# A hybrid decoder layer with routed experts: the order of the work between the router and the first expert

## The chip, the cores and the metric

The kernel runs on one core of a Trainium2 chip. The metric is the device time of one execution in microseconds. It is one program with its own queue of instructions for each engine: PE (TensorE), DVE (VectorE), ACT (ScalarE), POOL (GpSimd) and SP (SyncE, which issues nearly all loads). The engines run side by side and wait for each other by semaphores, written by hand.

## The reference

One decoder layer, applied to 256 prompt rows and 8 sample rows of 1024 values, all in fp32: a conditioned norm, a projection, window attention and an RWKV mixer side by side, an output projection, and then a mixture of 32 experts of which each row uses four. The change is in the last part:

```python
h2 = rms_norm(x, lw['norm2'], NORM_EPS) * (1.0 + sc2) + sh2      # sc2, sh2, gt2: from the conditioning vector c
logits = (h2 @ w_router + b_router)
top_v, top_i = lax.top_k(logits, 4)
gates = jax.nn.softmax(top_v, axis=-1)
# for each expert e, over the rows that chose it:
u = xe @ w1[e] + b1[e]
u_glu = jnp.minimum(u[:, :1024], 7.0)
u_lin = jnp.clip(u[:, 1024:], -7.0, 7.0)
y = (u_glu * jax.nn.sigmoid(1.702 * u_glu) * (u_lin + 1.0)) @ w2[e] + b2[e]
# y is weighted with the row's gate and summed over its four experts
x = x + gt2 * y
```

Each expert has 12 MB of weights (w1 8 MB, w2 4 MB); all 32 are used, so 403 MB are read.

## The kernel before

**Weights.** SP loads all weights in one order, in pieces of 2 MB, into six ring slots, two slots in the arena and a ninth made of two free stretches. An expert is six chunks: 0 to 3 of w1, 4 and 5 of w2. Chunk n of the first four experts (n from 0 to 23, expert n // 6) is issued by `first_load(n)`, in the order 0, 3, 6, 7, 2, 1, 8, 4, 5 and then 9, 10, 11 and so on. Each load first waits until the slot's last content has been used. Slots 4 and 5 hold the last two pieces of the conditioning weights, `mod10` and `mod11` (for the second gate, gt2), so chunk 4 waits for the end of `gate2(10, ...)` on TensorE and chunk 5 for the end of `gate2(11, ...)`. Chunk 9 waits until the first expert has used its chunk 0 (`w1_used`), 10 to 12 for its chunks 1 to 3, chunks 13 and 14 for the halves of its second product (`y2_done`). SP works through these waits one after the other. From the fifth expert on a loop does the same over eight slots.

**From the router to the first expert.** VectorE takes the top four of 32 logits of each row and makes `MSK` (which experts a row chose). TensorE counts by triangular products over `MSK` (lines 1467 to 1470) the position of each row within its expert (`POSM` on VectorE), and how many rounds of 56 prompt rows the fullest expert needs (one is usual). Each expert has 64 columns: 8 for the samples, which go through all experts, and 56 for prompt rows. VectorE turns positions into a one-hot matrix `OH` (`gather_slots`, line 2086), and TensorE gathers the normed rows `XR` by products with it (`gather`, line 1477) into a PSUM bank; ScalarE copies it out (`XGR`, line 817), and TensorE transposes it (`gather_transposed`, line 1484). To the transposed rows VectorE adds `SHX` (line 2114): the sample rows themselves in the sample columns, and in the other 56 the shift sh2 of the prompt. `SHX` comes from TensorE products of the sample rows with a constant (line 1511), copied by ScalarE (line 808). The sum, `XG`, is the stationary operand of the first product.

**Gates.** ScalarE takes Exp of the logits (line 810), VectorE the softmax over the four (lines 2107 to 2110) and writes the gates as a table `GTE` (line 2111), which TensorE transposes (`scatter_transposed`, line 1490) and ScalarE copies to `GT`; a product (line 1523) moves the samples' gates into `GATE`. `GT` with the constant row of b2 is the first use of `combine`, which adds gate times expert row to the accumulator `YA`. The second gate gt2 comes from `gate2(10)` and `gate2(11)`, whose rows ScalarE copies (`ML`, line 815) and TensorE transposes (line 1519). VectorE adds the bias, fills two broadcast tables and raises `gate2_ready` (lines 2126 to 2129), for which `combine` and ScalarE's loop wait.

**An expert** on TensorE: `first_product` (line 1548, four chunks of 16 products, `w1_used` after each), `combine` of the expert before (line 1503), transposes of the result (line 1557), gather and transposes for the next expert, `second_product` (line 1569, two chunks). The optional `before_last` of `first_product` runs a function between the third and the fourth chunk; before the change only the last two experts use it. The other engines' part of an expert stands in loops; VectorE first reads the round count.

**The order around the change** is the order in which each engine's instructions are written; nothing plans it at run time. On TensorE:

```python
gate2(10, range(KD)); gate2(11, range(4))
# positions: lines 1467 to 1470, after msk_ready
gate2(11, range(4, KD))
# shift: line 1511, after h2s_ready (the samples' rows, VectorE line 2074)
gather()              # after oh_ready
gather_transposed()   # after xr_evac (ScalarE line 817)
# tables: ML's transposes, scatter_transposed(GTE, TILES), line 1523
# read of the round count, then the experts
```

ScalarE's order is: rows of `XR` (line 804), the copy of `SHX`, Exp, the copy of `ML`, the copy of `XGR`. VectorE's order is: logits, top four, `MSK`, the samples' rows in four steps (line 2074), `POSM`, `OH`, the round count (lines 2097 to 2104), the gates and `GTE`, the sum `XG`, the tables.

Of the kernel before, what the change touches and what calls it, by code (L numbers as in the profile page):

```python
# [18 lines left out]
P = 128  # L19
D = 1024  # L20
KD = D // P
NP, NS = 256, 8
# [8 lines left out]
NE, FE, C = 32, 1024, 64  # L31
# [23 lines left out]
K_COLS = K_SH + C  # L55
# [12 lines left out]
def constants():  # L68

    c = np.zeros((P, K_COLS), np.float32)  # L70
    p = np.arange(P)[:, None]
    m = np.arange(P)[None, :]
    c[:, K_ID:K_ID + P] = p == m
    c[:, K_II:K_II + P] = p % 64 == m % 64
    c[:, K_BO:K_BO + P] = p // 64 == m // 64
    c[:, K_ONE:K_ONE + P] = 1.0
    c[:, K_US:K_US + P] = p < m
    s, t = p % 64, np.arange(64)[None, :]
    c[:, K_M2:K_M2 + 64] = t > s
    c[:, K_M2 + 64:K_M2 + 128] = t >= s  # L80
    for i, b in enumerate(LEVELS):
        c[:, K_LV + 64 * i:K_LV + 64 * i + 64] = (t // b % 2 == 1) & (s // b == t // b - 1)
    slot = np.arange(2 * C) % C
    c[:, K_IO:K_IO + 2 * C] = np.where(slot < NS, -1e6, slot + 1)
    c[:, K_IE:K_IE + NE] = np.arange(NE)
    dist = WINDOW - np.arange(KEYS)
    half = NE // 2
    far = half + (np.log(np.maximum(dist, 1).astype(np.float32) / half) / np.log(128 / half) * half).astype(np.int32)
    bucket = np.where(dist < half, dist, np.minimum(far, NE - 1))
    c[:, K_HM:K_HM + 4] = (p % 2 == np.arange(4) // 2) & (p // 64 == np.arange(4) % 2)  # L90
    c[:, K_SL:K_SL + 32] = (p % 8 // 2 == np.arange(32) // 8) & (p // 8 % 8 == np.arange(32) % 8)
    c[:, K_HH:K_HH + HQ] = p % 8 == np.arange(HQ)
    c[:, K_BB:K_BB + NS] = p // 8 == np.arange(NS)
    c[:, K_S4:K_S4 + NE] = p % NE == np.arange(NE)
    c[:NS, K_SH:K_SH + NS] = np.eye(NS)
    c[NS, K_SH:K_SH + C] = 1.0
    c[:NE, K_OB:K_OB + KEYS] = np.arange(NE)[:, None] == bucket[None, :]
    return c
# [26 lines left out]
def build(nc, io):  # L125
    with ExitStack() as ctx:
# [443 lines left out]
        def _(act):  # L570
# [236 lines left out]
            act.wait_ge(sem["pos_done"], 2)  # L807
            act.copy(SHX, ps[:, 1, :]).then_inc(sem["sqrt_done"], 1)
            act.wait_ge(sem["top_ready"], 1)
            act.activation(RNK[:, :, :], LG[:, :, :], ACT.Exp).then_inc(sem["top_exp"], 1)  # L810
            act.wait_ge(sem["ld_b2"], 32)
# [4 lines left out]
            act.wait_ge(sem["xr_done"], 1)  # L816
            act.copy(XGR, ps[:, 0, :]).then_inc(sem["xr_evac"], 1)
# [47 lines left out]
        def _(pe):  # L865
# [599 lines left out]
            gate2(11, range(4))  # L1465
# [5 lines left out]
            gate2(11, range(4, KD))  # L1471

            def gather():

                for n in range(2):
                    for s in range(2):
                        last = mm(ps[64 * s:64 * s + 64, 0, :], OH[:, n, :], XR[:, n, s * 512:s * 512 + 512],  # L1477
                                  start=(n == 0), stop=(n == 1))
                last.then_inc(sem["xr_done"], 1)
# [27 lines left out]
            pe.wait_ge(sem["h2r_evac"], 4)  # L1507
            pe.wait_ge(sem["h2s_ready"], 1)
            for b in range(KD):
                lo = b % 2 * 512 + b // 2 * P  # L1510
                last = mm(ps[:, 1, b * C:b * C + C], XR[0:NS + 1, 2, lo:lo + P], cst[0:NS + 1, K_SH:K_SH + C], start=True, stop=True)
            last.then_inc(sem["pos_done"], 1)
            pe.wait_ge(sem["oh_ready"], 1)
            gather()
            pe.wait_ge(sem["xr_evac"], 1)
            gather_transposed()
            pe.wait_ge(sem["a_evac"], a_end("mod11"))
            for j in range(2):
                last = tr(ps[:, 7, 2 * P + j * P:3 * P + j * P], ML[:, j * P:j * P + P], ID)
            last.then_inc(sem["a_done"], 1)  # L1520
            pe.wait_ge(sem["gte_ready"], 1)
            scatter_transposed(GTE, TILES)
            mm(ps[:, 4, 256:256 + NE], II[0:NS, :], RNK[0:NS, 2, :], start=True, stop=True).then_inc(sem["pos_done"], 1)
# [58 lines left out]
            def expert(j, h, gate=False):  # L1582
# [3 lines left out]
                first_product(j, h, gate_rows if gate else None)  # L1586
# [68 lines left out]
        def _(dve):  # L1655
# [413 lines left out]
            dve.wait_ge(sem["h2r_done"], 3)  # L2069
            for s in range(2):  # L2070
                for b in range(2):
                    lo = b * 2 * P
                    rows_of_x = XR[0:NS, 2, s * 512 + lo:s * 512 + lo + 2 * P].rearrange("t (j p) -> t j p", j=2)
                    last = v.scalar_tensor_tensor(out=rows_of_x, in0=ps[0:NS, 6 - s, lo:lo + 2 * P].rearrange("t (p j) -> t j p", j=2),
                                                  scalar=st[0:NS, 72:73], in1=rows_of_x, op0=ALU.mult, op1=ALU.add)
            last.then_inc(sem["h2s_ready"], 1)

            dve.wait_ge(sem["pos_done"], 1)
# [16 lines left out]
            gather_slots(slice(0, 1)).then_inc(sem["oh_ready"], 1)  # L2095

# [8 lines left out]

            dve.wait_ge(sem["top_exp"], 1)
# [5 lines left out]
            dve.wait_ge(sem["sqrt_done"], 3)  # L2112
            dve.wait_ge(sem["xg_done"], 1)
            v.tensor_tensor(XGf, ps[:, 5, :], SHX, ALU.add).then_inc(sem["xg_evac"], 1)
# [142 lines left out]
```

## Time and profile before

| | |
|---|---|
| time of the runs, median of 3 | 1280.71 us (1279.18 to 1281.91) |
| profiled execution: its own time, as the span from first to last instruction | 1276.6 us |
| mean granted clock of TensorE | 0.995 of full speed |
| busy: PE / DVE / ACT / POOL | 94% / 36% / 22% / 4% of the span |
| read from HBM | 463.94 MB, 367 GB/s over the span |
| chain that ended last | PE 66%, DMA 27%, ACT 3%, DVE 2% |

All stretches below are microseconds from the span's start. Busy TensorE includes matmuls that overlap; DMA is the mean busy share of the 16 DMA engines. In a timeline, a row gives start, length, engine, line, operation, tiles, form and count, and in brackets how long the engine was idle before it and what released it; consecutive instructions of one line are one row. SPq is the instruction of SP that issues a load.

### The profile page before, as it was taken

The numbers are of one execution on the slowest core, as the hardware profiler recorded it, in microseconds if no ns is written. First come the engines' busy times: TensorE is split into PE (matmuls) and PEld (weight loads), VectorE is DVE, ScalarE is ACT, GpSimd is POOL, SyncE is SP. The second block draws the span as 40 slices with busy tenths as digits, with TensorE's granted clock in tenths as the row PEclk, the third lists the DMA queues.
The fourth block names the chain that finished last, engine by engine and source line by source line (L and its number), as shares of the span: only waits on it lengthen the run. The fifth ranks groups of instructions, "written<-read, shape, count | busy, mean of one in ns | idle before, by whom it ended". The sixth has DMA issues, their size and how long they took to land.

```text
span 1276.6 us, 20795 instructions
## 1 busy us (share of the span) xinstructions
PE 1206.0 (94%) x8260; PEld 595.1 (47%) x8260; DVE 455.5 (36%) x1033; ACT 282.1 (22%) x525; POOL 53.2 (4%) x67
## 2 busy tenths in 40 slices
PE   7999999999999999999999999999998999999998
PEld 5887678788733333333333333333333333333333
DVE  3155756564442223322223333222222223332232
ACT  2013641120222112222122221121111122221211
POOL 0010624000000000000000000000000000000000
PEclk9999999999999999999999999999999999999999
DMA  9976331378699999999999999999999999999995
GB/s 362 367 275 245 116 105 70 102 256 317 248 394 422 421 429 427 428 426 429 429 428 428 428 429 429 430 428 428 428 428 430 429 429 428 428 428 428 428 428 236
DMA packets 56960, 467.24 MB, mean 366 GB/s; under 512 B 5197, under 2 KB 7505, under 8 KB 31802
## 3 DMA queue, kind: packets, MB, share of 16 engines
q1 hardware_dynamic: 54698, 461.10, 87.1%
q0 software_dynamic: 1664, 5.20, 1.5%
q8 instruction: 44, 0.72, 0.2%
q10 hardware_dynamic: 544, 0.13, 0.0%
q14 instruction: 10, 0.08, 0.0%
HBM read 463.94 MB, written 5.09 MB: 367 GB/s over the span
## 4 chain that ended last, share of the span: by engine, by line
PE 66%; DMA 27%; ACT 3%; DVE 2%; issue 1%; SPq 0%; POOL 0%; DVEq 0%; ACTq 0%
PE ps L1548 21%; DMA arena<-in_w 13%; DMA ring<-in_w 13%; PE ps L1569 12%; PE ps L965 5%; PE ps L1503 4%; PE ps L1477 3%; PE ps L955 2%; PE ps L1424 2%; PE ps L1392 2%; PE ps L1557 2%; PE ps L973 1%; PE ps L1484 1%; ACT PH L834 1%; PE ps L934 1%
## 5 line engine op out<-in xcount | busy, mean ns | idle before, releaser
L1548 PE MATMUL ps<-ring,PH 128*64 128x512 f32 x1536 | 340.9, 594 | 22.3 <-DMA ring<-in_w 22.1
L2140 DVE TENSOR_TENSOR SQ<-ps,SQ 128x528 f32<-128x528 f32 x124 | 79.1, 700 | 592.6 <-PE ps L1503 592.6
L1548 PEld LDWEIGHTS ps<-ring,PH 128*64 128x64 f32 x1536 | 108.3, 137 | 248.2 <-issue 200.4
L1569 PE MATMUL ps<-ring,PH 128*64 128x512 f32 x768 | 170.1, 595 | 0.3 <-DVE PH L2153 0.3
L829 ACT COPY PH<-ps 128x512 f32<-128x512 f32 x62 | 33.3, 589 | 393.2 <-PE ps L1548 393.2
L1548 PE MATMUL ps<-arena,PH 128*64 128x512 f32 x504 | 112.2, 594 | 8.2 <-DMA arena<-in_w 8.2
L1569 PEld LDWEIGHTS ps<-ring,PH 128*64 128x64 f32 x768 | 53.5, 137 | 99.9 <-issue 99.9
L1548 PEld LDWEIGHTS ps<-arena,PH 128*64 128x64 f32 x504 | 35.3, 137 | 83.3 <-issue 66.2
L1503 PE MATMUL ps<-PH 64*128 64x264 f32 x496 | 71.7, 408 | 0.0
L965 PE MATMUL ps<-PH,ring 128*128 128x264 f32 x304 | 69.3, 388 | 0.2 <-issue 0.2
L965 PEld LDWEIGHTS ps<-PH,ring 128*128 128x128 f32 x304 | 57.3, 190 | 10.7 <-issue 1.1
L1477 PE MATMUL ps<-XR,PH 128*64 128x512 f32 x256 | 62.0, 605 | 0.0
L1503 PEld LDWEIGHTS ps<-PH 64*128 64x128 f32 x496 | 42.5, 185 | 41.4 <-issue 25.1
L840 ACT COPY PH<-ps 128x512 f32<-128x512 f32 x31 | 18.2, 587 | 192.6 <-PE ps L1569 192.6
L955 PE MATMUL ps<-PH,ring 128*128 128x264 f32 x208 | 56.7, 414 | 0.1
L1569 PE MATMUL ps<-arena,PH 128*64 128x512 f32 x248 | 55.0, 596 | 0.0
L955 PEld LDWEIGHTS ps<-PH,ring 128*128 128x128 f32 x208 | 38.4, 196 | 8.4 <-issue 1.4
L829 ACT ACT_TABLE_LOAD x30 | 38.5, 1283 | 4.1 <-DVE RS L2129 3.6
L832 ACT ACT_TABLE_LOAD x30 | 38.5, 1283 | 0.5
L1557 PE MATMUL ps<-cst,PH 128*128 128x128 f32 x256 | 35.0, 280 | 0.7 <-ACT PH L853 0.7
L1484 PE MATMUL ps<-cst,PH 128*128 128x128 f32 x128 | 20.9, 286 | 13.0 <-ACT PH L834 11.9
L1557 PEld LDWEIGHTS ps<-cst,PH 128*128 128x128 f32 x256 | 27.4, 141 | 12.3 <-issue 10.7
(475 smaller groups left out, 1101.7 us busy)
## 6 DMA issues: line engine op xcount, KB each, us to landing
ring<-in_w SPq DMA_DIRECT2D x144, 2048.0 KB, 31.5
arena<-in_w SPq DMA_DIRECT2D x46, 2048.0 KB, 31.5
ring<-in_w_mod SPq DMA_DIRECT2D x12, 2048.0 KB, 15.4
ring<-in_w_in SPq DMA_DIRECT2D x8, 2048.0 KB, 11.6
ring<-in_w_o SPq DMA_DIRECT2D x2, 2048.0 KB, 11.0
ring<-in_w_in SPq DMA_DIRECT2D x2, 1024.0 KB, 18.0
ring<-in_w_pa SPq DMA_DIRECT2D x1, 2048.0 KB, 8.6
ring<-in_w_pb SPq DMA_DIRECT2D x1, 2048.0 KB, 9.3
```

What stands on the lines that cost most here:

```text
L829: act.copy(UR[:, h, :].rearrange("p (f r) -> p f r", f=4), ps[:, 2 + h, :].rearrange("p (r f) -> p f r", f=4)).then_inc(sem["ur_evac"], 1)
L832: act.activation(US_, UG, ACT.Sigmoid, scale=1.702).then_inc(sem["us_ready"], 1)
L955: last = mm(ps[:, GATE_BANK[b], 0:T], w[:, k, s * P:s * P + P], HT[:, k, :], start=(k == 0), stop=(k == KD - 1))
L965: last = mm(bank[:, 0:T], w[:, k, s * P:s * P + P], HT[:, k, :], start=(k == 0), stop=(k == KD - 1))
L1392: last = mm(ps[:, k % 4, 0:T], w[:, i, k * P:k * P + P], (OA, OT)[q][:, i, :], start=(i == 0), stop=(i == 3))
L1477: last = mm(ps[64 * s:64 * s + 64, 0, :], OH[:, n, :], XR[:, n, s * 512:s * 512 + 512], start=(n == 0), stop=(n == 1))
L1484: last = tr(ps[:, 5, k * P:k * P + P], XGR[:, k * P:k * P + P], ID)
L1503: last = mm(ps[:, bank + s, 0:T], YS[64 * s:64 * s + 64, p * P:p * P + P], GT[64 * s:64 * s + 64, :], start=True, stop=True)
L1548: last = mm(ps[64 * lin:64 * lin + 64, 2 + hh, :], XG[:, k % 4, k // 4, :], slot_row(slot, c, k % 2, lin * FE + hh * 512), start=(k == 0), ...
L1557: last = tr(ps[:, 2 + hh, f * P:f * P + P], UR[:, hh, f * P:f * P + P], ID)
L1569: last = mm(ps[64 * hh:64 * hh + 64, 4, :], AC[:, f, :], slot_row(slot, c, f % 4, hh * 512), start=(f == 0), stop=(f == NF - 1))
L2140: v.tensor_tensor(YA[:, p::4, :], ps[:, bank:bank + 2, 0:T], YA[:, p::4, :], ALU.add).then_inc(sem["comb_used"], 1)
```

## The change

On TensorE the positions come after the last step of `gate2(10)`, without the first four steps of `gate2(11)` in between; two steps of `gate2(11)` follow them, then the gather, then the shift, then the gather's transposes, and then the other six steps of `gate2(11)`. The shift's products have 9 columns instead of 64 (8 samples and one for the prompt), and ScalarE's copy spreads the ninth over 56 columns, in two copies instead of one. The transposes of `ML` and of `GTE` and the product of line 1523 become a function, `first_tables`, that runs in the first expert between its third and fourth chunk. On ScalarE Exp comes first, then the copy of `XGR`, then the shift's. On VectorE the samples' rows are done in two halves, one ahead of the positions and one behind `OH`, and the sum `XG` comes ahead of the gates. The constant table is 55 columns shorter.

```diff
-K_COLS = K_SH + C
+K_COLS = K_SH + NS + 1
...
-            act.wait_ge(sem["pos_done"], 2)
-            act.copy(SHX, ps[:, 1, :]).then_inc(sem["sqrt_done"], 1)
             act.wait_ge(sem["top_ready"], 1)
             act.activation(RNK[:, :, :], LG[:, :, :], ACT.Exp).then_inc(sem["top_exp"], 1)
+            act.wait_ge(sem["xr_done"], 1)
+            act.copy(XGR, ps[:, 0, :]).then_inc(sem["xr_evac"], 1)
+            act.wait_ge(sem["pos_done"], 2)
+            shift = SHX.rearrange("p (b c) -> p b c", c=C)
+            columns = ps[:, 1, 0:16 * KD].rearrange("p (b c) -> p b c", c=16)
+            act.copy(shift[:, :, 0:NS], columns[:, :, 0:NS])
+            act.copy(shift[:, :, NS:C], columns[:, :, NS:NS + 1].broadcast_to([P, KD, CP])).then_inc(sem["sqrt_done"], 1)
...
             act.wait_ge(sem["a_done"], a_end("mod11"))
             act.copy(ML, ps[:, 7, 0:2 * P]).then_inc(sem["a_evac"], 2)
-            act.wait_ge(sem["xr_done"], 1)
-            act.copy(XGR, ps[:, 0, :]).then_inc(sem["xr_evac"], 1)
...
             gate2(10, range(KD))
-            gate2(11, range(4))
             pe.wait_ge(sem["msk_ready"], 1)
...
-            gate2(11, range(4, KD))
+            gate2(11, range(2))
...
             pe.wait_ge(sem["h2r_evac"], 4)
+            pe.wait_ge(sem["oh_ready"], 1)
+            gather()
             pe.wait_ge(sem["h2s_ready"], 1)
             for b in range(KD):
                 lo = b % 2 * 512 + b // 2 * P
-                last = mm(ps[:, 1, b * C:b * C + C], XR[0:NS + 1, 2, lo:lo + P], cst[0:NS + 1, K_SH:K_SH + C], start=True, stop=True)
+                last = mm(ps[:, 1, 16 * b:16 * b + NS + 1], XR[0:NS + 1, 2, lo:lo + P], cst[0:NS + 1, K_SH:K_SH + NS + 1],
+                          start=True, stop=True)
             last.then_inc(sem["pos_done"], 1)
-            pe.wait_ge(sem["oh_ready"], 1)
-            gather()
             pe.wait_ge(sem["xr_evac"], 1)
             gather_transposed()
-            pe.wait_ge(sem["a_evac"], a_end("mod11"))
-            for j in range(2):
-                last = tr(ps[:, 7, 2 * P + j * P:3 * P + j * P], ML[:, j * P:j * P + P], ID)
-            last.then_inc(sem["a_done"], 1)
-            pe.wait_ge(sem["gte_ready"], 1)
-            scatter_transposed(GTE, TILES)
-            mm(ps[:, 4, 256:256 + NE], II[0:NS, :], RNK[0:NS, 2, :], start=True, stop=True).then_inc(sem["pos_done"], 1)
+            gate2(11, range(2, KD))
+
+            def first_tables():
+
+                pe.wait_ge(sem["a_evac"], a_end("mod11"))
+                for j in range(2):
+                    last = tr(ps[:, 7, 2 * P + j * P:3 * P + j * P], ML[:, j * P:j * P + P], ID)
+                last.then_inc(sem["a_done"], 1)
+                pe.wait_ge(sem["gte_ready"], 1)
+                pe.wait_ge(sem["sqrt_done"], 3)
+                scatter_transposed(GTE, TILES)
+                mm(ps[:, 4, 256:256 + NE], II[0:NS, :], RNK[0:NS, 2, :], start=True, stop=True).then_inc(sem["pos_done"], 1)
...
-                first_product(j, h, gate_rows if gate else None)
+                first_product(j, h, gate_rows if gate else first_tables if j is None and h == 0 else None)
...
-            dve.wait_ge(sem["h2r_done"], 3)
-            for s in range(2):
+            def sample_rows(s):
...
+            dve.wait_ge(sem["h2r_done"], 3)
+            sample_rows(0)
             dve.wait_ge(sem["pos_done"], 1)
...
             gather_slots(slice(0, 1)).then_inc(sem["oh_ready"], 1)
+            sample_rows(1).then_inc(sem["h2s_ready"], 1)
...
+            dve.wait_ge(sem["sqrt_done"], 3)
+            dve.wait_ge(sem["xg_done"], 1)
+            v.tensor_tensor(XGf, ps[:, 5, :], SHX, ALU.add).then_inc(sem["xg_evac"], 1)
             dve.wait_ge(sem["top_exp"], 1)
...
-            dve.wait_ge(sem["sqrt_done"], 3)
-            dve.wait_ge(sem["xg_done"], 1)
-            v.tensor_tensor(XGf, ps[:, 5, :], SHX, ALU.add).then_inc(sem["xg_evac"], 1)
             v.memset(GATE[:, 2, :], 0.0)
```

## Rows read from the trace of the kernel before

**Rows 1.** The page's row of DMA in 40 slices of 31.9 us.
```profile
DMA  9976331378699999999999999999999999999995
```

**Rows 2.** The chain that ended last, in order of time: start, length, what.
```profile
690.15 34.46 DMA arena<-in_w
```

**Rows 3.** The table of stretches, all engines; last columns granted clock, DMA share, GB/s.
```profile
338.50:341.00 2.50, 1.90 (x22) 1.43 (x22) 0.72 (x5) 2.11 (x3) 0.00 (x0) 1.00 0.92 249
341.00:359.00 18.00, 16.69 (x199) 11.30 (x201) 12.39 (x52) 6.13 (x12) 2.00 (x1) 0.91 1.01 427
359.00:363.00 4.00, 4.00 (x22) 1.69 (x20) 0.80 (x3) 1.28 (x1) 0.00 (x0) 1.00 0.78 240
...
380.00:388.00 8.00, 8.00 (x40) 2.61 (x38) 0.00 (x0) 1.87 (x2) 0.00 (x0) 1.00 0.94 358
...
690.00:1240.00 550.00, 512.57 (x2526) 188.11 (x2528) 163.53 (x406) 108.41 (x168) 0.00 (x0) 1.00 1.01 428
```

**Rows 4.** Timeline of SP: the issues of chunks 1, 5, 9 and 13.
```profile
337.74 0.33 SPq L421 DMA_DIRECT2D ring<-in_w  x1
...
348.88 0.33 SPq L421 DMA_DIRECT2D ring<-in_w  x1
...
359.23 0.33 SPq L421 DMA_DIRECT2D ring<-in_w  x1
...
379.60 0.33 SPq L421 DMA_DIRECT2D ring<-in_w  x1
```

**Rows 5.** Timeline of TensorE (PE) from the norm to the first product.
```profile
339.68 0.38 PE L1440 MATMUL ps<-cst,arena 128*128 128x1 f32 x2
...
342.91 3.89 PE L1458 MATMUL ps<-ring,cT 128*32 128x128 f32 x96
...
346.73 0.43 PE L1467 MATMUL ps<-PH,cst 128*128 128x64 f32 x2
...
347.74 1.08 PE L1458 MATMUL ps<-ring,cT 128*32 128x128 f32 x32
...
348.75 1.99 PE L1511 MATMUL ps<-cst,XR 9*128 9x64 f32 x16
...
350.68 1.94 PE L1477 MATMUL ps<-XR,PH 128*64 128x512 f32 x8
...
353.76 0.66 PE L1484 MATMUL ps<-cst,PH 128*128 128x128 f32 x4 [1.15 <-ACT PH L817]
...
355.55 13.95 PE L1548 MATMUL ps<-ring,PH 128*64 128x512 f32 x64 [0.15 <-issue]
```

**Rows 6.** Timeline of VectorE (DVE), the same stretch and the first expert's start.
```profile
345.35 1.64 DVE L2074 SCALAR_TENSOR_TENSOR XR<-ps,st,XR 8x256 f32<-8x256 f32 x4
...
347.85 0.23 DVE L2079 SCALAR_TENSOR_TENSOR PH<-ps,PH 128x64 f32<-128x64 f32 x1 [0.86 <-PE ps L1470]
...
354.56 0.69 DVE L2114 TENSOR_TENSOR PH<-ps,cst 128x512 f32<-128x512 f32 x1
...
357.64 0.19 DVE L2122 COPY PH<-ps 128x32 f32<-128x32 f32 x1
...
361.34 0.28 DVE L2086 TENSOR_TENSOR PH<-cst,PH 128x128 f32<-128x128 f32 x1
```

**Rows 7.** Timeline of ScalarE (ACT), the same stretch.
```profile
350.78 0.59 ACT L808 COPY cst<-ps 128x512 f32<-128x512 f32 x1 [6.33 <-PE ps L1511]
351.38 1.28 ACT L810 ACT_TABLE_LOAD   x1
352.68 0.28 ACT L810 ACTIVATE PH<-PH 128x96 f32<-128x96 f32 x1
```

**Rows 8.** Timeline of TensorE in the last expert, between its third and fourth chunk.
```profile
1252.22 0.44 PE L1490 MATMUL ps<-cst,PH 128*128 128x128 f32 x2
1252.59 1.49 PE L1630 MATMUL ps<-cst,XT 128*8 128x128 f32 x16
1254.00 3.65 PE L1548 MATMUL ps<-ring,PH 128*64 128x512 f32 x16
```

**Rows 9.** Stretches of line 1458 alone: PE, PEld, granted clock, DMA share, GB/s.
```profile
342.90:345.10 2.20, 2.19 (x44) 1.99 (x48) 0.50 0.98 410
```

More of the change, by code:

```diff
@@ L95, in constants @@
     c[:NS, K_SH:K_SH + NS] = np.eye(NS)
-    c[NS, K_SH:K_SH + C] = 1.0
+    c[NS, K_SH:K_SH + NS + 1] = 1.0
     c[:NE, K_OB:K_OB + KEYS] = np.arange(NE)[:, None] == bucket[None, :]
@@ L2073, in _ @@
                     rows_of_x = XR[0:NS, 2, s * 512 + lo:s * 512 + lo + 2 * P].rearrange("t (j p) -> t j p", j=2)
-                    last = v.scalar_tensor_tensor(out=rows_of_x, in0=ps[0:NS, 6 - s, lo:lo + 2 * P].rearrange("t (p j) -> t j p", j=2),
-                                                  scalar=st[0:NS, 72:73], in1=rows_of_x, op0=ALU.mult, op1=ALU.add)
-            last.then_inc(sem["h2s_ready"], 1)
+                    ins = v.scalar_tensor_tensor(out=rows_of_x, in0=ps[0:NS, 6 - s, lo:lo + 2 * P].rearrange("t (p j) -> t j p", j=2),
+                                                 scalar=st[0:NS, 72:73], in1=rows_of_x, op0=ALU.mult, op1=ALU.add)
+                return ins
+            dve.wait_ge(sem["h2r_done"], 3)
+            sample_rows(0)
             dve.wait_ge(sem["pos_done"], 1)
```

## The prediction

> **What bounds the kernel now.** The page comes first: its DMA row reads 9 in all slices from the twelfth to the last but one, and has holes before [rows 1]. The chain of waits then says what that means for the end: up to 690 us TensorE's own products follow each other, and from there on each turn of the chain holds some 34 us of waiting for expert weights, ring and arena in turn, until the last expert [rows 2]. So the end is the end of the weight stream plus a fixed tail, and a saving counts only if the stream has fewer holes. The table of stretches shows where they are [rows 3]: 427 to 428 GB/s is the full rate; between 359 and 363 us the core moves 240, between 380 and 388 us 358, and after that it stays full (428 from 690 to 1240). The holes cost (428-240)/428 x 4 = 1.76 us and (428-358)/428 x 8 = 1.31 us, together 3.07 us. No change of the order inside the routing can give more, since the loads issued before 346 us don't move.
>
> The queue's issues explain both holes [rows 4]. The chunk for slot 5 (last second-gate weights before it) is issued at 348.88; the next, chunk 9, needs the first expert's first chunk used, 359.23, and by then the queue is empty; chunk 13 needs its first half of the second product, 379.60, and again the queue is empty. A load into an empty queue is not at full rate at once: chunk 1 is issued at 337.74, and from 338.5 to 341 the core moved 249 GB/s [rows 3], i.e. 1.46 us worth of full rate, so it counts as if it began at 341-1.46 = 339.54, 1.80 us after its issue. Four chunks from there (2 MB each, 4.9 us at 428) end at 359.14, where the first hole begins. Chunk 9 counts from 359.23+1.80 = 361.03, four chunks more end at 380.6, and chunk 13 counts from 381.40. (The second hole measures 1.31 us where this gives 0.8, so 1.80 is a lower bound of that delay and 2.3 an upper one.)
>
> What sets chunk 9 is the start of the first product, 355.55. Backwards from it on TensorE and VectorE [rows 5, 6]: gathered rows plus shift at 354.56, the gather's transposes at 353.76, after TensorE had waited 1.15 us for ScalarE's copy. ScalarE was late because the shift's copy came first, then the load of Exp's table, 1.28 us [rows 7], Exp itself and two copies.
>
> **The change step by step.** Times are in the profiled execution.
>
> Positions: 96 gate instructions stand before them now, 64 after the change [rows 5]. 32 of that kind take 1.08 us, of which some 0.2 at the end lie under the next instruction, so the positions start 0.87 earlier, at 345.87 instead of 346.73, and VectorE gets them at 346.98 instead of 347.85 [rows 6]. VectorE must be free then: its sample-row steps, 1.64 us for four from 345.35, are now two (end 346.2). The slots are ready at 346.98+0.26+0.28 = 347.5. The other two sample steps follow to 348.3 under the gather; without that cover they would cost 0.8 us.
>
> Gather first: 347.60, and 1.94 us [rows 5] make 349.54. ScalarE is idle by then, as Exp and its table now run behind its row copies; the idle 6.33 us in front of L808 [rows 7] cover them (uncovered: 1.28+0.28). So the copy of the gathered rows (0.59, the shape of L808) ends at 350.16.
>
> Shift: 16 products start at 349.45. They take 64 columns now and 9 after the change, but the weights stay 9x128. The one-column products of L1440 still stand 0.11 us apart (two in 0.38, one in 0.27) and those of L1511 also 0.11 ((1.99-0.27)/15) [rows 5], so I take the old price, 1.9 us, as the upper bound, and 1.7 as the lower; they end at 351.3, past the copy, and the transposes (0.66) at 352.0. The Trainium skill's page TensorE: Matmul & The Clock Gate (section "Wait — 56ns, not 53.3ns?") has another floor: about 25 ns from start to start however few the columns. By that the 16 products would take an estimated 0.4 us; the rows with one column don't bear it out, and it is a rival below.
>
> ScalarE's shift copy becomes two. No row shows that pair; between 0.59 (one copy of 512) and 0.87 (0.59 and 0.28, a step of 96 columns) [rows 7] I take 0.7, as the two together have the 512 columns of the one: 352.1. VectorE's sum (0.69 at L2114) ends at 352.85, under the next step.
>
> Second-gate steps: 48 of these instructions (twelve groups; eight took 1.08) follow the transposes: 351.9 to 353.4. This stands on the path to the first product and, at once, on that to slot 5: its load goes out at 353.5, not at 348.88. Behind that wait in SP's queue stands only chunk 9, due at 357.3, so nothing else is held; POOL's clearing of the accumulators follows the first sum and is 2.4 us earlier.
>
> First product: 353.6 instead of 355.55, 1.95 us earlier, and so are the issues of chunks 9 to 11. (The read of the round count is issued by TensorE's sequencer while the 48 run; bounds 0 to 0.9 us of it uncovered, and I take 0.1.)
>
> Tables in the first expert: seven weight loads (2+3 transposes, one product in two) now stand between its third and fourth chunk. The nearest rows are the same kind of insertion in the last expert: 18 from 1252.22 to 1254.00 [rows 8], 0.1 us each; seven with the hand-over come to 0.7 to 1.2, taken 0.9. So chunk 12 and the second product gain only 1.95-0.9 = 1.05 us, and chunk 13 goes out at 378.55. What hangs on the tables: they end near 364.9; VectorE from L2122 to its slots takes 3.98 us [rows 6], so until 369.0, while the combination begins at 369.50-1.05 = 368.45. Making the first of its four blocks covers most of that half microsecond; beyond it each microsecond costs one. The gates and the gate tables' fill, now behind VectorE's sum, are less than the 357.64-352.96 = 4.7 us that lie today between Exp and L2122 [rows 6, 7]; they end near 357, eight microseconds ahead of their use.
>
> The constants get 55 columns shorter, 28 KB, 0.07 us of a load far ahead: nothing.
>
> **The sum.** New hole at slot 5: the queue now ends at 359.14-4.9 = 354.24, the load counts from 353.5+1.80 = 355.3: 1.06 us (1.6 with 2.3). It ends at 360.2; chunk 9, issued at 357.3, follows without a hole, and that of 359 is gone. Four chunks end at 379.8; chunk 13 counts from 378.55+1.80 = 380.35 instead of 381.40. From there all is as before, 1.05 us earlier: span 1276.6 to 1275.5. The median of the runs lies 4.1 us above this span; with the same distance, 1280.71-1.05 = 1279.7. A later slot 5 alone changes little, as the hole before 13 shrinks by it: up to 0.5 us. With the bounds of the parts (start 1.6 to 2.2 us earlier, tables 0.7 to 1.2) the gain is 0.4 to 1.5 us, 1279.2 to 1280.3.
>
> **Rivals.**
> *Both holes close.* If slot 5's load still meets a full queue, all 3.07 us come back: 1277.6. It needs the second-gate steps done near 352 and chunk 13 near 378; the order on TensorE, back to back from 347.6, speaks against it.
> *The narrow shift gets cheap.* With 16 products at a price by columns, TensorE waits for the copy instead (350.2), everything behind is 1.15 us earlier, slot 5 is at 352.35 and its hole gone (352.35+1.80 is before 354.24); five chunks end at 378.7, and chunk 13 counts from 377.4+1.80 = 379.2: 2.2 us, 1278.5. Against it stand the one-column rows.
> *Nothing moves.* The tables cost more, or the round count is uncovered, 1 us in all: 1280.7.
> *The clock falls: slower.* The granted clock was 0.50 from 342.9 to 345.1, after TensorE had had little but the one-column products of L1440; the gate steps then ran 44 in 2.20 us [rows 9], against 32 in 1.08 at full clock [rows 5]. The change lengthens a thin stretch: nine-column products, transposes. If the clock fell to 1.2 GHz from the gather on for as long as it did then (0.91 over 18 us [rows 3], so some 3.3 us at half), half of that, 1.7 us, would be lost: first product at 355.3, and with the tables chunk 13 at 380.25, 0.65 us later than before, 1281.4; it decides once it costs over 1.05 us. Against it: the kernel before has a thin stretch too, from the gather's end at 352.6 to 355.5, and 0.91 leaves no room for a second fall. The page TensorE: Matmul & The Clock Gate of the Trainium skill (section "What's actually happening") says that the slow state is the default and activity lifts it; the trace agrees (0.50 after the stretch of L1440).
>
> **Chances.** Forecast 0.64; both holes 0.09; cheap shift 0.05; nothing moves 0.09; clock 0.13. A change of this kernel under 0.2% (2.6 us) can't be told from none. Faster by more needs the first rival or a lucky pair of medians: 0.12; slower by more needs the clock twice: 0.04; the rest, 0.84, is same. The runs before spread over 2.7 us, so the range is 1278.1 to 1281.3: it holds the forecast, the cheap shift and nothing moves, and most of the clock.
>
> **What would show it.** Right: slot 5's issue near 353.5 and a dip in GB/s at 354 to 356; no dip at 359; the first product at 353.6; Exp's table load before 347; L1511 still 1.7 to 2.0 us; chunk 13 near 378.6 with a small dip. Wrong: slot 5 before 352, L1511 under 1 us, a granted clock of 0.50 between 347 and 356, or VectorE's slots in the first expert holding the combination back.

## The result, and the profile of the kernel after

The changed kernel takes 1275.32 us (median of 22 runs, 1272.48 to 1279.38), the kernel before on the same chip 1279.18 (22 runs, 1275.33 to 1283.28). The ratio is 0.9976, interval 0.9967 to 0.9986: 3.1 us less, 1.8 to 4.2. The forecast was 1.05 less, 1279.7, in a range from 1278.1 to 1281.3, so the measured time lies 2.8 us below the range. The profiled execution of the changed kernel has a span of 1273.4 us.

Its routing came 1.51 us later for a reason ahead of the change: chunk 1 was issued at 339.25 instead of 337.74 [rows 4]. (Two more executions of the two kernels issued it at 336.44 and 337.81, so it varies without an edit.) So all comparisons below count from chunk 1. The timeline of SP has the same issues as [rows 4], with chunk 4's (347.41) ahead of chunk 5's:

```profile
339.25 0.33 SPq L421 DMA_DIRECT2D ring<-in_w  x1
...
347.41 0.33 SPq L421 DMA_DIRECT2D ring<-in_w  x1
...
354.99 0.33 SPq L421 DMA_DIRECT2D ring<-in_w  x1
...
358.79 0.33 SPq L421 DMA_DIRECT2D ring<-in_w  x1
...
380.29 0.33 SPq L421 DMA_DIRECT2D ring<-in_w  x1
```

Chunk 5 now goes out 15.74 us after chunk 1 (11.14 before), chunk 9 19.54 (21.49) and chunk 13 41.04 (41.86): 0.82 us earlier where the forecast had 1.05. The table of stretches answers to [rows 3]:

```profile
342.50:355.50 13.00, 12.67 (x178) 9.29 (x180) 8.71 (x40) 5.80 (x11) 0.99 (x1) 0.87 1.01 430
355.50:358.50 3.00, 3.00 (x16) 1.22 (x14) 1.45 (x7) 0.00 (x0) 0.87 (x1) 1.00 0.77 251
358.50:380.00 21.50, 21.18 (x111) 8.98 (x109) 10.25 (x30) 5.92 (x10) 0.00 (x0) 1.00 1.01 429
380.00:384.00 4.00, 4.00 (x22) 1.36 (x20) 0.11 (x1) 0.27 (x1) 0.00 (x0) 1.00 0.96 352
```

The holes are now (430-251)/430 x 3 = 1.25 us behind slot 5's late load and (430-352)/430 x 4 = 0.73 us at chunk 13, together 1.98 instead of 3.07. That is 1.1 us less, what the forecast promised, and about a third of what was measured.

The rest shows only behind the routing. From chunk 13's issue to the end of the span the kernel before takes 1276.6-379.60 = 897.0 us and the changed one 1273.4-380.29 = 893.1. No instruction there was edited. The transfers from 520 to 1240 us, in the kernel before:

```profile
DMA packets 21169, 308.30 MB, mean 428 GB/s; under 512 B 2352, under 2 KB 2352, under 8 KB 2352
```

The same line of the changed kernel:

```profile
DMA packets 21235, 309.26 MB, mean 430 GB/s; under 512 B 2359, under 2 KB 2359, under 8 KB 2359
```

In equal time the changed kernel moves 0.96 MB more, 0.31%, with the queue full in both. Over the 890 us in which the stream sets the end that is 2.8 us. The packet records agree: from the first packet of the fifth expert's first chunk to the last packet of all the stream takes 826.7 us before and 823.9 after. The other 1.1 of the 3.9 us are the smaller hole behind chunk 13, and what varies between executions: the kernel before, profiled a second time (below), takes 895.8 instead of 897.0. The weights are the same 403 MB in the same pieces; something makes the transfers a little faster.

The timeline of TensorE answers to [rows 5]:

```profile
347.27 0.43 PE L1469 MATMUL ps<-PH,cst 128*128 128x64 f32 x2
...
349.08 1.94 PE L1479 MATMUL ps<-XR,PH 128*64 128x512 f32 x8 [0.16 <-DVE PH L2098]
350.95 1.95 PE L1515 MATMUL ps<-cst,XR 9*128 9x9 f32 x16
352.83 0.66 PE L1486 MATMUL ps<-cst,PH 128*128 128x128 f32 x4
353.41 1.52 PE L1461 MATMUL ps<-ring,cT 128*32 128x128 f32 x48
355.10 10.52 PE L1557 MATMUL ps<-ring,PH 128*64 128x512 f32 x48 [0.17 <-issue]
365.55 0.44 PE L1526 MATMUL ps<-cst,RS 128*128 128x128 f32 x2
...
366.54 3.65 PE L1557 MATMUL ps<-ring,PH 128*64 128x512 f32 x16
```

From the gather on TensorE runs back to back; the wait of 1.15 us for ScalarE is gone. The shift's 16 instructions (eight products, two instructions each) take 1.95 us with 9 columns, 1.99 with 64. ScalarE, answering to [rows 7]: Exp's table is loaded 3.6 us ahead of the copy of the gathered rows, and the shift's copy is the pair L814, L815, 0.65 us together.

```profile
346.17 1.28 ACT L808 ACT_TABLE_LOAD   x1
347.46 0.28 ACT L808 ACTIVATE PH<-PH 128x96 f32<-128x96 f32 x1
351.06 0.59 ACT L810 COPY PH<-ps 128x512 f32<-128x512 f32 x1 [3.31 <-PE ps L1479]
352.93 0.21 ACT L814 COPY cst<-ps 128x64 f32<-128x64 f32 x1 [1.29 <-PE ps L1515]
353.04 0.54 ACT L815 COPY cst<-ps 128x448 f32<-128x448 f32 x1
```

### The profile page after: what moved, and what is told of

It reads as the page before. It is cut to its first block, busy times and chain, and to the rows that moved or that the text cites. A ratio compares the mean times of both kernels' runs of the same rounds, so it can differ in the third digit from the quotient of the medians.

```text
span 1273.4 us, 20796 instructions
## 1 busy us (share of the span) xinstructions
PE 1208.5 (95%) x8260; PEld 598.2 (47%) x8260; DVE 455.1 (36%) x1033; ACT 283.3 (22%) x526; POOL 53.0 (4%) x67
## 4 chain that ended last, share of the span: by engine, by line
PE 67%; DMA 27%; ACT 2%; DVE 2%; issue 1%; SPq 0%; DVEq 0%
PE ps L1557 21%; DMA ring<-in_w 13%; DMA arena<-in_w 13%; PE ps L1578 12%; PE ps L968 5%; PE ps L1505 4%; PE ps L958 3%; PE ps L1479 3%; PE ps L1427 2%; PE ps L1395 2%; PE ps L1566 2%; PE ps L976 1%; PE ps L1486 1%; ACT PH L837 1%; PE ps L937 1%
## 5 line engine op out<-in xcount | busy, mean ns | idle before, releaser
L1557 PEld LDWEIGHTS ps<-arena,PH 128*64 128x64 f32 x504 | 35.4, 137 | 82.5 <-issue 66.1
L1566 PE MATMUL ps<-cst,PH 128*128 128x128 f32 x256 | 35.0, 280 | 0.7 <-ACT PH L856 0.7
L1578 PEld LDWEIGHTS ps<-arena,PH 128*64 128x64 f32 x248 | 17.0, 137 | 32.3 <-issue 32.3
```

Of the source, the lines that this page charges most:

```text
L1557: last = mm(ps[64 * lin:64 * lin + 64, 2 + hh, :], XG[:, k % 4, k // 4, :], slot_row(slot, c, k % 2, lin * FE + hh * 512), start=(k == 0), ...
L1566: last = tr(ps[:, 2 + hh, f * P:f * P + P], UR[:, hh, f * P:f * P + P], ID)
L1578: last = mm(ps[64 * hh:64 * hh + 64, 4, :], AC[:, f, :], slot_row(slot, c, f % 4, hh * 512), start=(f == 0), stop=(f == NF - 1))
```

## The experiments

**What the tensors' addresses are.** The tensors in SBUF follow each other in the order of their declarations, each rounded up to 32 bytes. In every partition the ring (98,304 bytes, slots 0 to 5) starts at 16512, the constants `cst` at 114816, then come `PH` and the arena (slots 6 and 7). With 1589 columns `cst` takes 6368 bytes, so `PH` starts at 121184 and the arena at 150752; with 1534 columns it takes 6144, and they start at 120960 and 150528. So the shorter table moved all that lies behind it by 224 bytes.

In each run below "MB" is what the core moved from 520 to 1240 us. It has two levels, 308.3 and 309.3, in every kernel but the last. Over 720 us these are 428.2 and 429.6 GB/s; the expectations call them 428.4 and 429.8. Chunk 13 is counted from chunk 1. A "fall" is a stretch of a few microseconds in the routing in which TensorE's granted clock is 0.50, half of full speed.

**Routing or layout?** Four kernels, the first two edited by one line, the others unedited.

```diff
-K_COLS = K_SH + C              # before_plus32
+K_COLS = K_SH + C + 8
-K_COLS = K_SH + NS + 1         # after_plus32
+K_COLS = K_SH + NS + 1 + 8
```

> The kernel before with 8 unused columns more in the constant table, so that every tensor allocated behind it lies 32 bytes higher and the arena starts at a multiple of 64 bytes, as it does after the change. Theory A (the part of the gain that the routing does not explain comes from where the shorter table puts the arena): the weight stream from 520 to 1240 us rises from 428.4 GB/s to about 429.7, and the time falls by 2 to 3 us against the kernel before, with the issues of chunks 5, 9 and 13 at their old distance from chunk 1. Theory B (the routing's order is all, and the two profiles differ in rate by chance): rate and time stay as before, within 1 us.

> The changed kernel with 8 unused columns more in the constant table: the arena lies 32 bytes higher and starts 32 bytes off a multiple of 64, as in the kernel before. Theory A: the stream falls back to about 428.4 GB/s, and only the routing's 0.8 to 1.1 us remain of the gain against the kernel before. Theory B: the gain stays at about 3 us.

> The changed kernel once more, in the same set of runs. Both theories: about 3 us under the kernel before. Theory A: the stream again near 429.7 GB/s from 520 to 1240 us. Theory B: the rate may be anywhere between 428 and 430.

> The kernel before once more, for a second profile of it. Theory A: the stream again near 428.4 GB/s from 520 to 1240 us. Theory B: the rate may be anywhere between 428 and 430.

| | median, us | ratio to before | interval | MB |
|---|---|---|---|---|
| old order, table 8 columns longer | 1275.36 | 0.9971 | 0.9952 to 0.9989 | 309.31 |
| new order, table 8 columns longer | 1278.10 | 0.999 | 0.9975 to 1.0005 | 308.34 |
| the changed kernel again | 1275.07 | 0.9967 | 0.9951 to 0.9983 | 309.32 |
| the kernel before again (one run) | 1274.38 | | | 308.29 |

The transfers from 520 to 1240 us, first of the old and then of the new order with 8 more columns:

```profile
DMA packets 21234, 309.31 MB, mean 430 GB/s; under 512 B 2355, under 2 KB 2355, under 8 KB 2355
```

```profile
DMA packets 21171, 308.34 MB, mean 428 GB/s; under 512 B 2351, under 2 KB 2351, under 8 KB 2351
```

Eight unused columns give the old order what the change gave, and take it from the new one. The new order alone is worth 0.1%, not told from zero, which fits the 1.1 us of the holes. (The single run of the kernel before was one without a fall: chunk 13 at 40.34 instead of 41.86, span 1272.6.)

**Which tensor?** The first of these puts the arena ahead of the table; each of the others moves some tensors by 32 bytes and leaves the rest.

```diff
-        arena = sb("arena", [P, 10 * 1024])     # arena_first: declared ahead of cst
+        pad = sb("pad", [P, 8])                 # ring_off32: ahead of the ring
+        pad = sb("pad", [P, 8])                 # later_on64: behind the arena
+        pad = sb("pad", [P, 8])                 # ph_on64: ahead of PH,
+        pad2 = sb("pad2", [P, 8])               #          and behind the arena
```

> The kernel before with one line moved: the arena is allocated ahead of the constant table, so the arena starts at a multiple of 64 bytes and everything else behind the table keeps its 32 bytes off. Theory A1 (a load into an arena slot that starts 32 bytes off is slower): the stream from 520 to 1240 us at about 429.7 GB/s and the time 2 to 3 us under the kernel before. Theory A2 (the engines' reads and writes of the other tensors, 32 bytes off, disturb the loads): 428.4 GB/s and the time of the kernel before, within 1 us.

> The kernel before with an unused tensor of 32 bytes ahead of the ring: now the six ring slots start 32 bytes off a multiple of 64, and the arena's two slots and the other tensors lie on one. Theory A1: six slots of eight off instead of two of eight, so three times the loss: 1.41 GB/s for two slots (429.78 against 428.37) become 4.2 for six, the stream near 425.5 GB/s from 520 to 1240 us, and the time 5 to 7 us over the kernel before. Theory A2: 429.7 GB/s and 2 to 3 us under it.

> The kernel before with 32 unused bytes between the arena and the tensors behind it: these (XT, the accumulator SQ, the normed rows XR, the biases) now start at multiples of 64 bytes; PH (the first product's operand, hidden values, slots) and the arena keep their 32 bytes off. Theory P (the accesses to PH disturb the loads): the stream from 520 to 1240 us at 428.4 GB/s. Theory S (those to the accumulator and the rows do): 429.8 GB/s. In between if both count.

> The kernel before with 32 unused bytes ahead of PH and as many behind the arena: PH and the arena start at multiples of 64 bytes, the tensors behind keep their 32 bytes off. The arena alone changed nothing in arena_first. Theory P: 429.8 GB/s from 520 to 1240 us. Theory S: 428.4 GB/s.

| | ring | PH | arena | MB | time, us | ratio |
|---|---|---|---|---|---|---|
| arena first | 16512 | 32 modulo 64 | 114816 | 308.41 | 1278.34 | 0.9998 (0.998 to 1.0016) |
| ring moved | 16544 | 121216 | 150784 | 309.31 | 1277.06 | 0.9981 (0.9964 to 0.9999) |
| tensors behind the arena moved | 16512 | 121184 | 150752 | 308.27 | 1276.76, one run | |
| PH and arena moved | 16512 | 121216 | 150784 | 309.30 | 1277.38, one run | |

PH and the arena together switch the level, the tensors behind them don't. (The single times say little, as the executions differ in their falls; the level is what counts here.) The run with the arena first seemed to clear the arena, and the run with the ring off 64 to clear the targets of the loads altogether. Both conclusions were wrong, as the last runs show; at the time they led into PH.

**Which access in PH?** Views of the expert phase inside PH are moved by 32 bytes while PH stays: the experts' operands and results (views), `UR` with a half of the ninth slot alone (ur), the operands together with the slot tables (slots), and all at once (all).

```diff
-        XG, GT = view(PT, 1542, 4, 2, C), view(PT, 2054, T)
+        XG, GT = view(PT, 1550, 4, 2, C), view(PT, 2062, T)
...
-        YS, UR = view(PT, 3598, 512), view(HTf, 1088, 2, 512)
+        YS, UR = view(PT, 3606, 512), view(HTf, 1080, 2, 512)
...
-        OH, OG = view(PT, 0, 3, C), view(PT, 192, 3, 2 * C)
+        OH, OG = view(PT, 8, 3, C), view(PT, 200, 3, 2 * C)
```

> The kernel before, PH at its old place, but within PH the operands XG, GT, UG, UL, US, AC and YS start 8 floats higher, so that their addresses modulo 64 bytes are those of the changed kernel; UR and the slot tables keep theirs. If the accesses to these operands disturb the loads: 429.8 GB/s from 520 to 1240 us. If those to UR or the slot tables do: 428.4.

> The kernel before, PH at its old place, but within PH the rows UR (and the gathered rows XGR in its first half) start 8 floats lower, on a multiple of 64 bytes. If the accesses to UR disturb the loads: 429.8 GB/s from 520 to 1240 us, else 428.4.

> The kernel before with PH at its old place (32 modulo 64 bytes), but with all that the experts and the routing use inside its table region, the slot tables OH, OG, POSM, GATE and GTE included, 32 bytes higher, so on multiples of 64; only UR stays off. If it is the start of the slot tables that the rate of the weight stream hangs on, 520 to 1240 us run at 429.8 GB/s; if PH counts as a whole, or together with UR, 428.4. Routing as before: chunk 13 at 41.9 us after chunk 1 with one fall of the clock, 43.6 with two.

> The same with UR 32 bytes lower too: all the experts' views in PH lie at the changed kernel's addresses modulo 64, although PH itself still starts at 32. Theory (the addresses of the engines' accesses decide): 429.8 GB/s over 520 to 1240 us. Rival (something else goes with the start of PH, such as what the first phases wrote there or another tensor's place): 428.4.

308.27, 308.27, 308.28 and 308.34 MB (1279.59, 1278.15, 1279.63 and 1277.05 us, one run each): none of these moves changes the level.

**The packets by slot.** The packet records of these runs, sorted by the slot that they fill (mean ns of the middle 80 of a load's 128 packets of 16 KB; median over the slot's loads from 520 to 1240 us):

| | slots 6, 7 (arena) | slots 0, 1 | slots 2 to 5 |
|---|---|---|---|
| before | 615.5, 615.4 | 614.3, 614.6 | 614.7 to 615.1 |
| after | 611.2, 611.0 | 611.0, 612.1 | 614.7 to 615.0 |
| arena first | 615.0, 614.7 | 614.8, 614.8 | 614.7 to 615.0 |
| ring moved | 611.3, 611.0 | 611.0, 612.4 | 614.6 to 614.8 |

The gain falls on loads into the arena and on the two that follow them in the order; loads into the other four slots are as slow as ever. Four of eight loads faster by 0.65% make 0.32%, and the stream gained 0.31%. That points at the targets again, so the arena and PH were moved one at a time:

```diff
+        pad = sb("pad", [P, 8])                 # arena_on64: between PH and the arena,
+        pad2 = sb("pad2", [P, 8])               #             and behind the arena
+        pad = sb("pad", [P, 8])                 # ph_alone64: ahead of PH,
+        pad2 = sb("pad2", [P, 8])               #             and between PH and the arena
```

> The kernel before with 32 bytes between PH and the arena, and 32 more behind it: only the arena moves (150752 to 150784, a multiple of 64), PH stays at 121184. The arena holds the ring's slots 6 and 7. Theory A, the place of these two slots as targets of the loads decides: 429.8 GB/s over 520 to 1240 us. Theory B, the start of PH decides: 428.4. Theory C, both must lie on 64: 428.4.

> The kernel before with 32 bytes ahead of PH and 32 between PH and the arena: PH starts at 121216, a multiple of 64, the arena at 150816, which is 32 modulo 64 as before. Theory A: 428.4 GB/s. Theory B: 429.8. Theory C: 428.4.

The transfers from 520 to 1240 us with the arena alone moved:

```profile
DMA packets 21237, 309.33 MB, mean 430 GB/s; under 512 B 2357, under 2 KB 2357, under 8 KB 2357
```

The same line with PH alone moved:

```profile
DMA packets 21166, 308.30 MB, mean 428 GB/s; under 512 B 2349, under 2 KB 2349, under 8 KB 2349
```

It is the arena's start, and not PH's: PH moved alone lies 128 bytes past a multiple of 256, as it does in the changed kernel (1278.84 and 1279.36 us, one run each, with two falls in the first and one in the second). No run separates what a load writes into a slot from what TensorE reads out of it, as both move with the slot's start; that the packets sort by the slot being filled, slots 0 and 1 apart, speaks for the writes. Packets into slots 6 and 7 take 611.4 and 611.0 ns with the arena moved, 615.2 and 616.1 with PH moved. At the higher level the arena starts at 150528 or 150784, multiples of 256; at the lower one at 150752, 150560, 150816 or 114816, and none of these is. The last is a multiple of 128, which explains the run with the arena first. And the ring, 16512 or 16544, was never on 256, so moving it by 32 bytes could show nothing.

**The routing's own pieces.** Three variants of the changed kernel: the shift as transposes of the samples' rows with an identity (8 instructions for 16; the rows then have to hold the whole shift, not the difference); the tables back ahead of the first product; all of `gate2(11)` ahead of the positions.

```diff
-                last = mm(ps[:, 1, 16 * b:16 * b + NS + 1], XR[0:NS + 1, 2, lo:lo + P], cst[0:NS + 1, K_SH:K_SH + NS + 1],
-                          start=True, stop=True)
+                last = tr(ps[:, 1, 16 * b:16 * b + NS + 1], XR[0:NS + 1, 2, lo:lo + P], ID[0:NS + 1, 0:NS + 1])
...
-            chain(v.tensor_tensor(DSX[:, :, 0:NS], modT[:, 24:32, 1:9], modT[:, 24:32, 0:1].broadcast_to([P, KD, NS]), ALU.subtract))
+            chain(v.tensor_copy(DSX[:, :, 0:NS], modT[:, 24:32, 1:9]))
```

> The changed kernel with the shift's eight products (16 instructions with a constant) replaced by eight transposes of the samples' rows; for that the rows' shift is kept whole instead of as a difference from the prompt's. Theory (TensorE's order up to the first product sets chunks 5, 9 and 13, and chunk 13 sets the stream): L1515 falls from 1.95 us to about 1.0; chunks 5, 9 and 13 are issued 0.9 us earlier counted from chunk 1 (14.9, 18.7 and 40.1 instead of 15.75, 19.55 and 41.05), and the end is 0.5 to 0.9 us earlier than in the changed kernel. Rival (ScalarE's two copies of the shift and VectorE's sum are what the first product waits for): chunks 9 and 13 gain under 0.3 us.

> The changed kernel with the gate tables back in front of the first product. Theory (the stream hangs on chunk 13 alone, as long as slot 5's chunk covers the wait for chunk 9): chunk 9 goes out 1.1 us later counted from chunk 1 (20.65 instead of 19.55), chunks 12 and 13 as in the changed kernel (31.0 and 41.05), and the end, from chunk 1, is the same within 0.3 us. Rival (the first product's start sets the stream): the end is 1.1 us later.

> The changed kernel with all eight steps of the last second gate ahead of the positions. Theory (chunk 13 sets the stream, slot 5's late load costs nothing by itself): chunk 5 is back at 9.6 to 9.7 us after chunk 1 or 11.2 at a fallen clock, the hole in the stream at 354 to 358 is gone, but the positions start 1.3 us later and VectorE's sum is no longer covered, so the first product starts 0.6 to 1.0 us later, chunk 13 goes out that much later than in the changed kernel, and the stream loses 0.6 to 1.0 us more up to 180 us after chunk 1. Rival (the hole at slot 5 is what eats the gain): the stream loses about 1 us less.

The transposed shift, timeline of TensorE:

```profile
346.64 1.94 PE L1479 MATMUL ps<-XR,PH 128*64 128x512 f32 x8 [0.16 <-DVE PH L2097]
348.51 0.66 PE L1515 MATMUL ps<-cst,XR 9*128 9x9 f32 x8
349.26 0.66 PE L1486 MATMUL ps<-cst,PH 128*128 128x128 f32 x4
349.84 1.52 PE L1461 MATMUL ps<-ring,cT 128*32 128x128 f32 x48
351.52 8.80 PE L1556 MATMUL ps<-ring,PH 128*64 128x512 f32 x40 [0.16 <-issue]
```

From the gather to the first product it takes 4.88 us where the changed kernel takes 6.02, and the hole at slot 5 is gone. Time 1273.84, ratio 0.9963 (0.9944 to 0.9981), span 1270.0. Part of its lead in the profile (chunk 13 at 39.31) is an execution without a fall. That it beats the changed kernel is likely but not shown, as the intervals overlap.

The tables ahead of the first product: 1280.69 us, one run. Its execution had two falls, as had the profiled one of the old order with 8 more columns, so these two compare best: chunk 9 at 22.33 against 23.18 and chunk 13 at 42.69 against 43.56. The new order without the tables' move thus gains 0.87 us at chunk 13, about as much as with it (0.82). That is one pair of profiles, and the second falls lie apart in them (14.7 us behind chunk 1 here, over gate steps and tables; 17.8 there, over the first product), so a few tenths stay open.

The gate steps first: 1274.04 us, one run, two falls; chunk 5 at 9.95, 9 at 22.35, 13 at 43.84, no earlier than the old order's 43.56 with two falls. TensorE has a gap ahead of the gather and one ahead of the first product:

```profile
346.87 1.94 PE L1479 MATMUL ps<-XR,PH 128*64 128x512 f32 x8 [0.74 <-DVE PH L2097]
...
352.21 8.35 PE L1556 MATMUL ps<-ring,PH 128*64 128x512 f32 x30 [0.93 <-DVE PH L2120]
```

With slot 5 early the hole moves back to chunk 9: 168 GB/s from 356 to 360, (430-168)/430 x 4 = 2.4 us, longer here also because of the second fall.

**Both starts on 256.** The transposed shift with 128 bytes ahead of the ring and 128 ahead of the arena:

```diff
+        pad = sb("pad", [P, 32])
         ring = sb("ring", [P, 6, 8, 512])
...
+        pad2 = sb("pad2", [P, 32])
         arena = sb("arena", [P, 10 * 1024])
```

> The changed kernel with the transposed shift, and 128 bytes ahead of the ring and 128 ahead of the arena, so that both start on multiples of 256 (16640 and 150784). In all kernels so far the ring, slots 0 to 5, started at 16512 or 16544, off 256; the arena, slots 6 and 7, started on 256 in every fast one (150528, 150784) and off it in every slow one (150752, 150560, 150816, 114816). Theory: a target on 256 decides, slot by slot: slots 2 to 5 fall from 615 to 611 ns for a packet, the rate rises from 429.8 to about 431.2 GB/s, some 3 us less over the stretch: 1271, ratio 0.994. Rival: only the arena matters (or 64 does, on which the ring lies already): 429.8 GB/s, 1274, ratio 0.9963 as for the transposed shift alone.

```profile
DMA packets 21313, 310.39 MB, mean 431 GB/s; under 512 B 2368, under 2 KB 2368, under 8 KB 2368
```

1269.59 us (1268.72 to 1273.20, 7 runs), ratio 0.9933 (0.991 to 0.9956): 8.6 us less than the kernel before, and the only kernel with a third level, 310.39 MB. All eight slots now take 611.0 ns a packet. From chunk 13 to the end it needs 890.0 us, the transposed shift alone 893.3, both without a fall. The intervals of the two ratios overlap a little; the level and the packets show the difference more sharply. So does the stream itself, from the first packet of the fifth expert's first chunk to the last packet of all: 826.1 to 828.3 us in the ten profiles at the lower level, 823.8 to 825.7 in the nine at the higher, 820.5 here.

## Why the prediction was wrong

The forecast moved the time in the right direction by a third of what was measured. The step that failed is this one: "The constants get 55 columns shorter, 28 KB, 0.07 us of a load far ahead: nothing." The load itself is nothing, but the table's length sets where the arena starts, 150752 or 150528, and so whether four of the eight slots, the arena's two and the two loaded after them, take a packet in 611 or 615 ns. That is 308.3 to 309.3 MB in 720 us, 2.8 us by the end. The profile's GB/s with a full queue (427 to 428) were taken as the full rate whatever the layout; "From there all is as before" was an assumption that no row had tested.

A part of the distance is only the base. The forecast of 1279.7 starts from the median of three runs, 1280.71; over 22 runs the kernel before takes 1279.18. From there the forecast would be 1278.1, and 2.8 us (2.0 by the ratio) are still missing.

The Trainium skill has a rule that bears on the 256: DMA: Bandwidth & Descriptors, section "How a descriptor splits into AXI transactions", says that a transaction has to start at a multiple of 256 bytes, and that a descriptor starting between two of them pays for an additional, partly unused one. It is stated for what is read; here the target moved, and the runs agree in the 256. By its count a 16 KB piece that starts 128 bytes past a boundary costs 516 beats instead of 512, an estimated 0.8%, and one that starts 32 or 224 past it 513 or 519, an estimated 0.2 or 1.4%. Measured are 615 against 611 ns, 0.65%, at 32, 128 and 224 alike, so the runs don't bear out that the price grows with the distance.

Why slots 0 and 1 run at 611 to 612 too once the arena is on 256, and what carries over from one load to the next, stays open.

The other steps, by their own numbers, shifted by the 1.51 us:

- Positions at 345.87 came at 347.27-1.51 = 345.76; the gather at 347.60 at 347.57; the shift, 1.7 to 1.9, took 1.95, just over its bound; ScalarE's pair, 0.7, took 0.65; slot 5's load at 353.5 went out at 353.48; the first product at 353.6 began at 353.59; chunk 9 at 357.28 went out at 357.28.
- The tables, taken 0.9 (0.7 to 1.2): chunk 9 gains 1.95 us and chunk 13 0.82, so they and the hand-over cost 1.13. Chunk 13 went out at 378.78 instead of 378.55. That moving them gained anything in itself is not shown: with the tables back chunk 13 gained as much against the old order.
- The new hole, 1.06 (1.6 with the longer delay): 1.25. The holes' sum was forecast at 3.07-1.05 = 2.02 and is 1.98.
- "Both holes close" didn't happen. Where the transposed shift removes slot 5's hole, the core still moves 385 GB/s from 376.5 to 380.5, a hole of (430-385)/430 x 4 = 0.42 us ahead of chunk 13.
- "The narrow shift gets cheap" didn't happen with products: nine columns cost what 64 cost, about 0.11 us apart. The Trainium skill's floor of about 25 ns from start to start (TensorE: Matmul & The Clock Gate, section "Wait — 56ns, not 53.3ns?") is not reached by these fp32 products; they stay well above it. The rival's price was right: where the transposed shift makes it cheap, what follows is 1.14 us earlier (forecast 1.15).
- "The clock falls" didn't happen in the profiled execution: the granted clock is 0.55 from 342.5 to 346, as in the kernel before, and 0.99 from 346 to 355.5. The second fall exists all the same: profiles of the old order have none, one or two falls, two variants of the new order have two, the changed kernel's own profiles one. So it goes with the execution rather than with the order (below), and the argument that 0.91 leaves no room for it held for one execution only.

So the routing is worth about 1 us, as forecast, by the holes and by chunk 13. In the times that alone is 0.999, with an interval that includes no change.

## What to carry to other kernels

Where a stream of loads sets the end, as here, look at the bytes moved in a stretch that no edit touches before explaining a gain by the edit. A change in the size of any tensor moves all that are allocated behind it; give buffers that large loads fill a start on a multiple of 256 bytes, and check it again whenever a declaration ahead of them changes. The test is cheap: the unchanged kernel with a few unused columns.

## What the runs showed of the hardware

A 16 KB packet into a slot that starts on a multiple of 256 takes 611 ns, into one that starts 32, 128, 160 or 224 bytes past it 615; the exception are loads into slots 0 and 1, which are at 611 to 612 even off 256 as long as the arena is on it. With none, two or all eight slots on 256 the core moves 308.3, 309.3 or 310.4 MB in 720 us.

TensorE's granted clock falls to 0.50 (1.2 GHz) none, one or two times between the norm and the first expert, in executions of the same order. The first fall follows the one-column products of the norm, the second the thin stretch from the gather on. The old order with 8 more columns had both; its stretches of all engines (granted clock third from last):

```profile
345.50:349.00 3.50, 3.50 (x78) 3.07 (x80) 3.33 (x15) 1.90 (x4) 0.00 (x0) 0.60 0.97 407
349.00:358.00 9.00, 7.85 (x104) 5.57 (x94) 4.50 (x20) 3.12 (x6) 0.00 (x0) 1.00 1.02 430
358.50:362.00 3.50, 3.49 (x10) 1.29 (x12) 3.10 (x11) 0.04 (x1) 1.86 (x1) 0.51 0.97 417
362.00:365.00 3.00, 3.00 (x18) 1.21 (x16) 0.80 (x3) 1.28 (x1) 0.00 (x0) 1.00 0.38 96
```

The second fall takes the start of the first product, and the hole behind it grows: 96 GB/s from 362 to 365. Its price is chunk 13 at 43.56 instead of 41.86, 1.7 us; the first fall's is 1.52 (40.34 without one). Profiles of this kernel compare only at an equal number of falls: with different ones the difference is larger than all that the routing was changed for.
